# A recurrent stage taken apart: convolution and gates among the projection's matmuls, decay and scan among the attention heads

## The chip, the cores and the metric

The kernel runs on the 8 cores of one Trainium2 chip, the same program on each with its own data. The metric is the device time in microseconds of the slowest core.

## The reference, cut to what matters

One layer of a hybrid decoder. Each token is normalised and projected once; the columns of the projection are u and gate of a recurrent unit (512 each) and q, k, v of attention (8 heads of 64). The change touches the order of the recurrent unit and of what runs beside it.

```python
def lru_group(u, gate, conv_prev, h0, ...):
    uc, new_conv = causal_depthwise_conv(u, conv_prev, conv_w, conv_b)      # width 4
    r = sigmoid(block_diag(uc, w_a, b_a)); i = sigmoid(block_diag(uc, w_x, b_x))
    log_a = -8.0 * r * softplus(-lam); a = exp(log_a)
    bx = sqrt(-expm1(2.0 * log_a)) * (i * uc)
    h_t = a_t * h_{t-1} + bx_t                                              # scan over tokens
    return h * gelu(gate), new_conv, h[:, -1]

# attention: every head over keys at distances 0..128 step 1, 0..512 step 4, 0..2048 step 16
# merge: y = concat(rmsnorm(y_lru), rmsnorm(y_attn)) @ w_out;  x = x + y
# then:  x = x + swiglu(rmsnorm(x));  final rmsnorm
```

There are 4 prompts of 8192 tokens and 32 decode samples of 4 tokens.

## The kernel before

Each core has half of one prompt (4096 own tokens) and 4 decode samples, and it first runs the recurrent unit over the 4096 tokens before its own half (the halo), since the scan's state and the last 2048 keys and values come from there. Tokens go in slices of 512. There are three parts.

*Halo phase, 8 slices.* Slices 0 to 3 need u alone, slices 4 to 7 also k and v. Beside it the FFN weights are converted from f32 to bf16 through SBUF into scratch tensors (`ffn_convert`): 32 pieces of gate and up weights, 22 of down weights, each a load by SyncE's queue, a cast (even pieces on VectorE, odd ones on ScalarE), a store by GpSimd's queue. Two buffers take turns, and all stores write under one key, so that each waits for the one before it. A piece is issued each time a hook is called. Before, `stage_L` has 12 hooks: 4 in the convolution and gates, 4 in the exponentials, 4 in the scan.

*Own phase, 8 slices.* `stage_A` normalises four blocks of 128 tokens and transposes them, then projects chunk by chunk (8 matmuls of 128x512 each) into PSUM banks 0 to 3 in turn: 4 chunks of u (copied out by ScalarE), 4 of gate (GELU on ScalarE), 4 of q and 4 of k (copied by VectorE), 4 of v (ScalarE). K and V go to scratch tensors in DRAM by GpSimd's queue. In slices 4 to 7 k and v go to the window outputs as well. `stage_L` then runs the recurrent unit: for each of 4 chunks of 128 channels a convolution (4 VectorE instructions), a bf16 copy (ScalarE), two block-diagonal matmuls into the single banks 4 and 5, two sigmoids; then 4 exponentials; then for each chunk square and square root (ScalarE), two products, the scan, a copy of the state and the product with the GELU (VectorE). `stage_B` loads K and V back and runs 8 heads; a head's masked exponentials feed the products with V, and `FIN` divides by the sum: a reciprocal on one partition of VectorE, a matmul that spreads it, a product. `stage_C` is output projection and FFN, with its weights streamed by SyncE.

*Decode samples* come last and are not touched.

The order on each engine is the order in which the program is written. A small scheduler derives the semaphore waits from keys for buffers, and `S.barrier()` makes the next instruction of every engine, and SyncE's next DMA, wait for the last one of all engines and for all DMAs issued before. Before, a barrier stands between `stage_L` and `stage_B` and on both sides of `stage_C`. `ovl` is one large SBUF tensor in which the stages lay out their buffers; the profile shows its name for nearly all of them. L428 is the helper that issues every DMA.

ScalarE evaluates GELU, sigmoid, exponential, square root and SiLU with tables that have to be loaded; the instructions ACT_TABLE_LOAD in the profile are put in by the compiler where the function asks for another table than the one there.

## Time and profile before

| what | value |
|---|---|
| two timed runs | 4423.4 and 4512.3 us, median 4467.85 us |
| profiled execution | 4414.5 us, span of its slowest core 4412.9 us |
| spans of the 8 cores | 4384.8 to 4412.9 us, granted clock 0.737 to 0.742 |
| busy | TensorE 57%, weight loads 30%, VectorE 33%, ScalarE 25% of the span |
| halo phase | up to 765.35 us |
| an own slice | about 420 to 434 us from one `stage_C` to the next |
| of it, slice 1 | projection 1211.8 to 1249.2, recurrent stage to 1282.2, attention to 1407.2 us |
| spacing of a slice's reciprocals (one a head) | 12.3 to 13.9 us, most 13.6 us |

The page describes one execution on the slowest core. Busy time is instructions at work; the granted clock is TensorE's, as a share of 2.4 GHz. A timeline row gives the start, the time taken, the engine, the line of the kernel, output and inputs, how many instructions were merged, and in brackets how long the engine was idle before and what released it. All times are from the start of the span.

### The profile page before, as it was taken

Reading aid. Unit: us, or ns where it says so; the run is one execution under the profiler, and the core shown is the slowest. Engines: PE = TensorE matmul, PEld = TensorE weight load, DVE = VectorE, ACT = ScalarE, POOL = GpSimd, SP = SyncE. Lnnn points to the kernel's source line nnn. Section 1 sums busy time; section 2 is a strip of 40 time slices with the busy share of each in tenths; the row PEclk is TensorE's granted clock in tenths of the full one; section 3 lists DMA queues with packets and bytes.
Section 4 is the critical chain, followed back from the end, with each engine's and each line's share of the span. In section 5 each row is a group of like instructions: output and inputs, shape, how many; then the busy total and the mean of one; then the engine's idle time right before and its main releaser. Section 6 shows DMA issues by size and latency. Waiting matters only on the chain.

```text
span 4412.9 us, 42418 instructions; the slowest of 8 cores (4384.8 to 4412.9 us)
## 1 busy us (share of the span) xinstructions
PE 2520.6 (57%) x12862; PEld 1303.8 (30%) x12862; DVE 1469.4 (33%) x2386; ACT 1120.2 (25%) x1856; POOL 136.0 (3%) x207
## 2 busy tenths in 40 slices
PE   0211344468556854695468556846774676477654
PEld 0100111253224323332333233324322432253232
DVE  1233445352144214412431353135313421352131
ACT  1333344322132113212321232132212221322121
POOL 1011000000000000000000000000000000000000
PEclk9755666668866976697579757975796588758865
DMA  5354421203421432152115212511251125103445
GB/s 146 108 156 149 143 79 39 73 10 108 150 64 33 119 116 64 34 153 91 55 51 168 78 55 70 170 58 55 81 167 48 54 92 166 62 32 103 146 154 159
DMA packets 202279, 425.56 MB, mean 96 GB/s; under 512 B 29926, under 2 KB 55910, under 8 KB 201034
## 3 DMA queue, kind: packets, MB, share of 16 engines
q1 hardware_dynamic: 184714, 367.49, 26.8%
q0 software_dynamic: 17344, 55.36, 3.8%
q8 instruction: 110, 1.80, 0.2%
q14 instruction: 111, 0.91, 0.1%
HBM read 367.44 MB, written 55.32 MB: 96 GB/s over the span
## 4 chain that ended last, share of the span: by engine, by line
PE 45%; DMA 18%; DVE 16%; ACT 9%; issue 7%; SPq 3%; DVEq 0%; ACTq 0%; POOL 0%; POOLq 0%
PE psum L933 7%; PE psum L936 7%; PE psum L601 6%; DMA ovl<-wd_s 6%; DVE ovl L844 5%; PE psum L831 5%; PE psum L954 4%; PE psum L816 3%; PE psum L846 3%; SPq L428 2%; PE psum L898 2%; DMA ovl<-Vscr 2%; DMA wu_s<-ovl 2%; DMA wg_s<-ovl 2%; ACT ovl L572 2%
## 5 line engine op out<-in xcount | busy, mean ns | idle before, releaser
L582 PE MATMUL psum<-ident_b,ovl 128*128 128x128 bf16 (+1 forms) x520 | 64.3, 301 | 676.3 <-DVE ovl L577 647.5
L954 PE MATMUL psum<-ovl 128*128 128x512 bf16 (+1 forms) x1452 | 367.3, 396 | 133.6 <-DMA ovl<-wd_s 70.7
L601 PE MATMUL psum<-ovl,w_in_bf 128*128 128x512 bf16 (+1 forms) x1536 | 345.8, 389 | 62.4 <-ACT u_extA L622 28.7
L933 PE MATMUL psum<-ovl 128*128 128x512 bf16 (+1 forms) x1584 | 354.0, 366 | 29.0 <-DMA ovl<-wg_s 16.7
L936 PE MATMUL psum<-ovl 128*128 128x512 bf16 (+1 forms) x1584 | 346.8, 361 | 8.2 <-DMA ovl<-wu_s 8.2
L940 DVE TENSOR_TENSOR ovl<-ovl,psum 128x512 bf16<-128x512 f32 (+1 forms) x198 | 124.8, 630 | 572.8 <-PE psum L936 552.8
L821 ACT ACTIVATE ovl<-psum 128x512 bf16<-128x512 f32 x256 | 149.5, 598 | 611.5 <-PE psum L816 484.8
L844 DVE RECIPROCAL ovl<-psum 1x512 f32<-1x512 f32 x64 | 214.7, 3355 | 151.2 <-PE psum L838 151.2
L582 PEld LDWEIGHTS psum<-ident_b,ovl 128*128 128x128 bf16 (+1 forms) x520 | 49.2, 136 | 695.3 <-issue 695.3
L846 PE MATMUL psum<-ovl,ones_f 1*64 1x512 f32 x128 | 121.1, 1046 | 231.6 <-DVE ovl L844 231.6
L831 PE MATMUL psum<-ovl 128*65 128x128 bf16 x1024 | 232.0, 488 | 18.8 <-DMA ovl<-Vscr 14.4
L954 PEld LDWEIGHTS psum<-ovl 128*128 128x128 bf16 (+1 forms) x1452 | 130.6, 99 | 369.5 <-issue 265.2
L939 ACT ACTIVATE ovl<-psum 128x512 f32<-128x512 f32 (+1 forms) x198 | 109.0, 551 | 510.8 <-PE psum L933 510.7
L601 PEld LDWEIGHTS psum<-ovl,w_in_bf 128*128 128x128 bf16 x1536 | 149.1, 104 | 258.5 <-issue 117.0
L933 PEld LDWEIGHTS psum<-ovl 128*128 128x128 bf16 x1584 | 146.3, 100 | 204.1 <-issue 45.5
L831 PEld LDWEIGHTS psum<-ovl 128*65 128x65 bf16 x1024 | 194.3, 238 | 41.5 <-issue 41.5
L936 PEld LDWEIGHTS psum<-ovl 128*128 128x128 bf16 x1584 | 146.4, 100 | 182.6 <-issue 21.8
L786 PE MATMUL psum<-qT,ovl 64*128 64x128 bf16 x512 | 65.8, 307 | 230.8 <-DMA ovl<-Kscr 230.8
L960 DVE TENSOR_TENSOR ovl<-psum,ovl 128x1024 f32<-128x1024 f32 (+1 forms) x33 | 40.3, 1221 | 408.9 <-PE psum L954 408.9
L816 PE MATMUL psum<-qT,ovl 64*128 64x128 bf16 x1280 | 172.2, 294 | 0.0
L822 DVE TENSOR_TENSOR ovl<-ovl,mxa 128x512 bf16<-128x512 bf16 x256 | 108.7, 425 | 174.2 <-ACT ovl L821 170.9
L816 PEld LDWEIGHTS psum<-qT,ovl 64*128 64x128 bf16 x1280 | 137.0, 123 | 98.5 <-issue 98.5
(193 smaller groups left out, 3075.7 us busy)
## 6 DMA issues: line engine op xcount, KB each, us to landing
ovl<-wd_s SPq DMA_DIRECT2D x374, 256.0 KB, 3.3
ovl<-wg_s SPq DMA_DIRECT2D x198, 256.0 KB, 2.7
ovl<-wu_s SPq DMA_DIRECT2D x198, 256.0 KB, 2.7
ovl<-xs SPq DMA_DIRECT2D x96, 512.0 KB, 3.9
ovl<-Vscr SPq DMA_DIRECT2D x40, 650.0 KB, 12.0
ovl<-Kscr SPq DMA_DIRECT2D x32, 640.0 KB, 8.2
o_y<-ovl POOLq DMA_DIRECT2D x32, 512.0 KB, 3.2
ovl<-w_gate SPq DMA_DIRECT2D x16, 704.0 KB, 5.6
```

The costliest lines, as they stand in the source:

```text
L582: S.pe(lambda e, kc=kc, b=b, pv=pv: e.transpose(pv[:, kc * 128: kc * 128 + bs], xnb[b][0:bs, kc * 128:(kc + 1) * 128], ident_b[0:bs, 0:bs] ...
L601: S.pe(lambda e, kc=kc, pb=pb: e.matmul(bank(pb)[:, 0:NT], lhsT=w_in_bf[:, kc, col0:col0 + 128], rhs=xnT[:, kc, 0:NT], start=(kc == 0), st ...
L816: S.pe(lambda e, kcol=kcol, out=out: e.matmul(out, lhsT=kh[:, kcol:kcol + 509:4], rhs=qh[:, r:SUB:4], start=True, stop=True), reads=[("KT" ...
L821: S.act(lambda e: e.activation(out=Ex[r][:, :], in_=bank(bx_), func=AF.Exp, scale=0.125), reads=pk(bx_), writes=[("Ex", r)])
L831: S.pe(lambda e, kb=kb: e.matmul(bank(ob)[0:65, r:SUB:4], lhsT=V4x[:, 5 * r + kb, hs], rhs=Ex[r][:, (kb - 1) * 128:kb * 128], start=False, ...
L844: S.dve(lambda e: e.reciprocal(out=rz[64:65, 0:SUB], in_=bank(ob)[64:65, 0:SUB]), reads=pk(ob), writes=["rz"])
L846: S.pe(lambda e: e.matmul(bank(7)[0:64, 0:SUB], lhsT=ones_f[64:65, 0:64], rhs=rz[64:65, 0:SUB], start=True, stop=True), reads=["rz", "ones ...
L933: S.pe(lambda e, kc=kc, rb=rb, pg=pg: e.matmul(bank(pg)[:, 0:NT], lhsT=wgr[rb][:, kc, :], rhs=xn2T[:, kc, 0:NT], start=(kc == 0), stop=(kc ...
L936: S.pe(lambda e, kc=kc, rb=rb, pg=pg: e.matmul(bank(pg + 1)[:, 0:NT], lhsT=wur[rb][:, kc, :], rhs=xn2T[:, kc, 0:NT], start=(kc == 0), stop ...
L939: S.act(lambda e, pg=pg, sgb=sgb: e.activation(out=sgb[:, 0:NT], in_=bank(pg)[:, 0:NT], func=AF.Silu), reads=pk(pg), writes=[("sg", f % 2)])
L940: S.dve(lambda e, f=f, pg=pg, sgb=sgb: e.tensor_tensor(out=hmid[:, f, 0:NT], in0=sgb[:, 0:NT], in1=bank(pg + 1)[:, 0:NT], op=ALU.mult), re ...
L954: S.pe(lambda e, f=f, ts=ts, half=half, pb=pb, rb=rb: e.matmul(bank(pb)[0:bs, :], lhsT=hmid[:, f, ts], rhs=wdr[rb][:, half * 512:(half + 1 ...
```

## The change

`stage_L` is replaced by three functions. `L1_pre(c, ub)` is the convolution and the bf16 copy of chunk c, `L1_post(c, ub)` its two matmuls and two sigmoids, and `L2_gen` is a generator of 9 steps: an exponential each (4), scan work of a chunk each (4), and the copy of the last three columns of u (1).

In `stage_A` the four `L1_pre` follow the u chunks. In own slices one `L1_post` follows each gate chunk; in the halo the four `L1_post` follow `L1_pre`, ahead of k and v. In own slices `L2_gen` is advanced by a hook that `stage_B` calls twice a head, so that the steps fall into heads 0 to 4, and the barrier stands between projection and attention. In the halo each step of `L2_gen` issues one conversion piece. The buffers of the recurrent unit get a fixed place at 58 KB of `ovl`, and those of the conversion move to the middle. All arithmetic stays the same.

```diff
+                if not smp:
+                    for c in range(4):
+                        L1_pre(c, ub)
                 if mode == "own":
                     for c in range(4):
...
                         fm_proj(512 + c * 128, ev)
+                        if not smp:
+                            L1_post(c, ub)
...
+                elif not smp:
+                    for c in range(4):
+                        L1_post(c, ub)
...
-        def stage_L(own, last=False, ub=0, hook=None):
+        def L1_pre(c, ub):
+            S.dve(lambda e: e.tensor_scalar(out=uc[:, c, :], in0=u_ext[:, c, 3:3 + SUB], scalar1=cw[:, c, 3:4], scalar2=cb[:, c:c + 1], op0=ALU.mult, op1=ALU.add),
...
+            S.act(lambda e: e.activation(out=ucb[:, c, :], in_=uc[:, c, :], func=AF.Copy), reads=[("uc", c)], writes=[("ucb", c)])
+
+        def L1_post(c, ub):
...
+            S.act(lambda e: e.activation(out=rr[:, c, :], in_=bank(4)[:, 0:SUB], func=AF.Sigmoid, bias=b_a[:, c:c + 1], scale=1.0), reads=pk(4) + ["b_a"], writes=[("rr", c)])
...
+        def L2_gen(own, last=False, ub=0):
...
             for c in range(4):
...
+                yield
...
             QK1(0); X1(0)
             for h in range(NH):
                 QKx(h, 0); Xx(h, 0); QKx(h, 1); Xx(h, 1)
+                if hook:
+                    hook()
                 PV1(h)
                 QKx(h, 2); Xx(h, 2); QKx(h, 3); Xx(h, 3); XF(h)
+                if hook:
+                    hook()
                 if h + 1 < NH:
                     QK1(h + 1); X1(h + 1)
...
-            stage_L(own=False, ub=s % 2, hook=lambda: next(cgen, None))
+            for _ in L2_gen(False, ub=s % 2):
+                next(cgen, None)
...
-            stage_L(own=True, last=(s == NSUB - 1), ub=s % 2)
             S.barrier()
...
-            stage_B(s)
+            l2 = L2_gen(True, last=(s == NSUB - 1), ub=s % 2)
+            stage_B(s, hook=lambda: next(l2, None))
+            for _ in l2:
+                pass
             S.barrier()
```

Three places in the order of the engines show it. First ScalarE in the projection of an own slice, as it was before: L622 copies u, L628 is the GELU, L647 copies v, L698 is the bf16 copy, L703 and L705 are the sigmoids.

```order
L622 ACTIVATE u_extA<-psum 128x512 x4
L628 ACTIVATE gg<-psum 128x512 x4
L647 ACTIVATE ovl<-psum 128x8x64 x4
L698 ACTIVATE ovl<-ovl 128x512
L703 ACTIVATE ovl<-psum,b_a 128x512
L705 ACTIVATE ovl<-psum,b_x 128x512
```

And the same place now (L624 copies u, L711 is the bf16 copy, L633 the GELU, L718 and L719 the sigmoids, L657 copies v):

```order
L624 ACTIVATE u_extA<-psum 128x512 x4
L711 ACTIVATE ovl<-ovl 128x512 x4
L633 ACTIVATE gg<-psum 128x512
L718 ACTIVATE ovl<-psum,b_a 128x512
L719 ACTIVATE ovl<-psum,b_x 128x512
L633 ACTIVATE gg<-psum 128x512
L718 ACTIVATE ovl<-psum,b_a 128x512
L719 ACTIVATE ovl<-psum,b_x 128x512
```

The sigmoids of a chunk stand between two GELUs, and all four bf16 copies stand ahead of the first one.

TensorE at that place now (L603 is the projection, L716 and L717 are the gate matmuls, L612 projects v):

```order
L603 MATMUL psum<-ovl,w_in_bf 128x512 x8
L716 MATMUL psum<-ovl,Wa_bd 128x512
L717 MATMUL psum<-ovl,Wx_bd 128x512
L603 MATMUL psum<-ovl,w_in_bf 128x512 x64
L612 MATMUL psum<-w_in_bf,ovl 128x512 x32
```

The matmuls of q and k (x64) and of v stand behind the last gate matmuls.

VectorE in the third head of an own slice now: L836 masks the spaced scores, L840 the far ones and L807 the next head's near ones; L735 to L741 are one chunk of the scan; L858 is the reciprocal. Before, the rows of the scan were not there.

```order
L836 TENSOR_TENSOR ovl<-ovl,mxa 128x512 x2
L840 TENSOR_TENSOR ovl<-ovl,mxf 128x512
L735 TENSOR_TENSOR ovl<-ovl 128x512
L736 TENSOR_TENSOR ovl<-ovl 128x512
L737 SCALAR_TENSOR_TENSOR ovl<-ovl,hstate 128x512
L739 COPY hstate<-ovl 128x1
L741 TENSOR_TENSOR ylru<-ovl,gg 128x512
L807 TENSOR_TENSOR ovl<-ovl,m1 128x512 x2
L858 RECIPROCAL ovl<-psum 1x512
```

A second chunk stands in the same head ahead of the first of these rows, and the fourth head has two more.

## Rows read from the trace of the kernel before

**Rows 1.** Table by stretches, core 2: TensorE, weight loads, VectorE, ScalarE, GpSimd, clock, DMA.
```profile
1249.00:1282.00 33.00, 3.62 (x8) 0.54 (x8) 18.60 (x29) 18.76 (x28) 0.76 (x1) 0.57 0.05 17
```

**Rows 2.** Timeline, own slice 1, projection: start us, us, engine, line.
```profile
1211.84 3.57 PE L601 MATMUL psum<-ovl,w_in_bf 128*128 128x512 bf16 x8 [0.94 <-DVE ovl L584]
...
1214.78 15.55 PE L601 MATMUL psum<-ovl,w_in_bf 128*128 128x512 bf16 x69
...
1220.92 0.60 ACT L622 ACTIVATE u_extB<-psum 128x512 f32<-128x512 f32 x1 [1.13 <-PE psum L601]
...
1229.57 0.69 DVE L633 CAST qT<-psum 128x512 bf16<-128x512 f32 x1 [17.88 <-PE psum L601]
```

**Rows 3.** Timeline, own slice 1, last evacuations and LRU stage.
```profile
1242.55 0.54 DVE L691 TENSOR_SCALAR ovl<-u_extB,cw,cb 128x512 f32<-128x512 f32 x1
...
1245.58 0.54 DVE L691 TENSOR_SCALAR ovl<-u_extB,cw,cb 128x512 f32<-128x512 f32 x1
...
1248.55 0.60 ACT L647 ACTIVATE ovl<-psum 128x512 bf16<-128x512 f32 x1 [1.13 <-PE psum L610]
...
1254.17 0.69 ACT L703 ACTIVATE ovl<-psum,b_a 128x512 f32<-128x512 f32 x1 [0.82 <-PE psum L699]
1254.76 0.68 ACT L705 ACTIVATE ovl<-psum,b_x 128x512 f32<-128x512 f32 x1
...
1264.43 0.61 ACT L719 ACTIVATE ovl<-ovl 128x512 f32<-128x512 f32 x1
1265.12 1.28 ACT L720 ACT_TABLE_LOAD   x1
1266.41 0.72 ACT L720 ACTIVATE ovl<-ovl,one_t 128x512 f32<-128x512 f32 x1
...
1267.24 0.69 DVE L721 TENSOR_TENSOR ovl<-ovl 128x512 f32<-128x512 f32 x1 [12.51 <-ACT ovl L720]
...
1270.89 0.68 DVE L721 TENSOR_TENSOR ovl<-ovl 128x512 f32<-128x512 f32 x1
...
1282.16 2.86 SPq L428 DMA_DIRECT2D ovl<-Kscr  x4
```

**Rows 4.** Timeline, own slice 5: last copy of the projection, first K load.
```profile
2948.81 0.69 DVE L668 COPY ovl<-psum 128x512 f32<-128x512 f32 x1 [2.17 <-DMA o_kwin<-ovl]
...
2986.39 3.05 SPq L428 DMA_DIRECT2D ovl<-Kscr  x4
```

**Rows 5.** Timeline, slice 1, and DMA issues (KB each, median us to landing): the V store.
```profile
1249.77 0.76 POOL L428 DMA_DIRECT2D Vscr<-ovl  x1 [2.67 <-ACT ovl L698]
...
Vscr<-ovl POOLq DMA_DIRECT2D x12, 520.0 KB, 3.8
```

**Rows 6.** Timeline, slice 1, one head of attention.
```profile
1337.77 1.35 PE L816 MATMUL psum<-qT,ovl 64*128 64x128 bf16 x10
...
1338.67 1.19 ACT L821 ACTIVATE ovl<-psum 128x512 bf16<-128x512 f32 x2 [8.69 <-PE psum L816]
...
1346.00 3.35 DVE L844 RECIPROCAL ovl<-psum 1x512 f32<-1x512 f32 x1 [1.88 <-PE psum L838]
```

**Rows 7.** Timeline, GpSimd's DMA issues: stores of gate and up, then of down weights.
```profile
276.24 1.08 POOL L428 DMA_DIRECT2D wg_s<-ovl  x1 [24.33 <-DVE ovl L695]
...
345.73 1.17 POOL L428 DMA_DIRECT2D wu_s<-ovl  x1 [5.82 <-DMA wu_s<-ovl]
...
471.22 0.54 POOL L428 DMA_DIRECT2D wd_s<-ovl  x1 [24.54 <-ACT ovl L698]
...
519.04 0.54 POOL L428 DMA_DIRECT2D wd_s<-ovl  x1 [3.53 <-DMA wd_s<-ovl]
```

**Rows 8.** Timeline, halo phase: first and last step of one normalisation, end of the phase.
```profile
156.92 1.05 ACT L572 ACTIVATE ovl<-ovl 128x1024 bf16<-128x1024 f32 x1
...
172.14 0.29 ACT L574 ACTIVATE ssq<-ssq,eps_t 128x1 f32<-128x1 f32 x1
...
765.35 0.23 DVE L1117 TENSOR_SCALAR hstate<-hstate,flag_t 128x4 f32<-128x4 f32 x1 [0.45 <-DVE u_extA L732]
```

More of the change, by code:

```diff
@@ L505, in build_nc @@
         HW = DFF // 2
-        cv_f = [ov_top(16896, [128, HW]), ov_top(16896 - 5632, [128, HW])]
-        cv_b = [ov_top(16896 - 11264, [128, HW], BF16), ov_top(16896 - 11264 - 2816, [128, HW], BF16)]
+        CVB = (OVL * 2 - 36 * 1024) if os.environ.get("KCV", "mid") == "mid" else 16896
+        cv_f = [ov_top(CVB, [128, HW]), ov_top(CVB - 5632, [128, HW])]
+        cv_b = [ov_top(CVB - 11264, [128, HW], BF16), ov_top(CVB - 11264 - 2816, [128, HW], BF16)]
+        L_OFF = 58 * 1024 // 2
         def ffn_convert():
@@ new lines, in L_bufs @@
+        def L_bufs():
+            ovl_pos[0] = L_OFF
+            d = {}
+            d["uc"] = ov([128, 4, SUB])
+            d["ucb"] = ov([128, 4, SUB], BF16)
+            d["rr"] = ov([128, 4, SUB])
+            d["ii"] = ov([128, 4, SUB])
+            d["tmp"] = [ov([128, SUB]), ov([128, SUB])]
+            d["hb"] = [ov([128, SUB]), ov([128, SUB])]
+            return d
+        def L1_pre(c, ub):
+            d = L_bufs()
+            uc, ucb = d["uc"], d["ucb"]
+            u_ext = u_ext2[ub]
+            S.dve(lambda e: e.tensor_scalar(out=uc[:, c, :], in0=u_ext[:, c, 3:3 + SUB], scalar1=cw[:, c, 3:4], scalar2=cb[:, c:c + 1], op0=ALU.mult, op1=ALU.add),
+                  reads=[("u_ext", ub, c), ("u_carry", ub), "cb"] + CWK, writes=[("uc", c)])
+            for j in (2, 1, 0):
+                S.dve(lambda e, j=j: e.scalar_tensor_tensor(out=uc[:, c, :], in0=u_ext[:, c, j:j + SUB], scalar=cw[:, c, j:j + 1], in1=uc[:, c, :], op0=ALU.mult, op1=ALU.add),
+                      reads=[("u_ext", ub, c), ("u_carry", ub), ("uc", c)] + CWK, writes=[("uc", c)])
+            S.act(lambda e: e.activation(out=ucb[:, c, :], in_=uc[:, c, :], func=AF.Copy), reads=[("uc", c)], writes=[("ucb", c)])
@@ new lines, in L1_post @@
+        def L1_post(c, ub):
+            d = L_bufs()
+            ucb, rr, ii = d["ucb"], d["rr"], d["ii"]
+            S.pe(lambda e: e.matmul(bank(4)[:, 0:SUB], lhsT=Wa_bd[:, c, :], rhs=ucb[:, c, :], start=True, stop=True), reads=[("ucb", c), "Wa_bd"], writes=pk(4))
+            S.pe(lambda e: e.matmul(bank(5)[:, 0:SUB], lhsT=Wx_bd[:, c, :], rhs=ucb[:, c, :], start=True, stop=True), reads=[("ucb", c), "Wx_bd"], writes=pk(5))
+            S.act(lambda e: e.activation(out=rr[:, c, :], in_=bank(4)[:, 0:SUB], func=AF.Sigmoid, bias=b_a[:, c:c + 1], scale=1.0), reads=pk(4) + ["b_a"], writes=[("rr", c)])
+            S.act(lambda e: e.activation(out=ii[:, c, :], in_=bank(5)[:, 0:SUB], func=AF.Sigmoid, bias=b_x[:, c:c + 1], scale=1.0), reads=pk(5) + ["b_x"], writes=[("ii", c)])
@@ L714, in stage_L @@
+        def L2_gen(own, last=False, ub=0):
+            d = L_bufs()
+            uc, rr, ii, tmp, hb = d["uc"], d["rr"], d["ii"], d["tmp"], d["hb"]
+            u_ext = u_ext2[ub]
+            for c in range(4):
+                S.act(lambda e, c=c: e.activation(out=rr[:, c, :], in_=rr[:, c, :], func=AF.Exp, scale=cvec[:, c:c + 1]), reads=[("rr", c), "cvec"], writes=[("rr", c)])
+                yield
             for c in range(4):
@@ L733, in stage_L @@
                   reads=[("u_ext", ub, c) for c in range(4)], writes=[("u_carry", 1 - ub)])
+            yield
         def finalize_head(h, ob, NTq, otmp, rz):
```

35 lines of the change are left out of this document (2 added, 33 removed).

## The prediction, made before the changed kernel ran

> **What bounds the kernel now.** I read the page first (TensorE is busy a little over half of the span, so the question is what it waits for), then the core list (all eight cores alike, so any core will do), then the table by stretches, and then the timeline of one own slice and of the halo phase. Three things are to be seen.
>
> In an own slice the projection keeps TensorE full until the last V evacuation starts at 1248.55. Then come 33 us in which TensorE works 3.62 us [rows 1]: VectorE's convolution, ScalarE's gates, the decay and the scan follow each other, and SyncE issues the first K load at 1282.16, behind the barrier [rows 3]. That stage is what the change takes away as a stage. In slices 4 to 7 the window stores make VectorE late, so the hole is longer: 2949.50 to 2986.39 in slice 5, 36.9 us [rows 4].
>
> In attention every head is one serial chain: scores, exponentials, masks, products with V, reciprocal, spread, next head. From a head's first score matmul to its reciprocal it is 8.23 us (1337.77 to 1346.00) [rows 6], and VectorE's queue is in order: the reciprocal stands behind whatever was put ahead of it.
>
> In the halo phase the FFN weights are converted beside the LRU stage. Every store to the scratch tensors waits for the store before: ten intervals in 69.49 us, so 6.95 us a piece for gate and up weights, and eleven in 47.82, so 4.35 us, for down weights [rows 7]. A cast needs the buffer of the store two pieces earlier, and it blocks its engine's queue meanwhile. This chain, not TensorE, sets the first halo cycles.
>
> **Own slices, part by part.** *Removed:* 1249.15 (end of the last V evacuation) to 1282.16, 33.0 us in slices 0 to 3 [rows 3], 36.9 in 4 to 7 [rows 4].
>
> *Uncovered:* the barrier now stands right behind the projection, and it waits for the V store, which the stage hid. That is issued at 1249.77 and lands 3.8 us later (median) [rows 5]: 4.4 us behind the evacuation; in slices 4 to 7 the store is issued about 1.2 us behind the last VectorE copy, so 5.0.
>
> *Gates inside the projection.* Convolution: the fourth u evacuation starts at 1220.92 and the first Q one, five chunks later, at 1229.57, so a chunk of the projection is 1.73 us [rows 2] and the first u evacuation ends at about 1216.3. A convolution chunk takes 3.03 us (1242.55 to 1245.58), so the fourth is done at 1228.4 and its copy on ScalarE at about 1229.2. All four copies stand ahead of the first GELU in ScalarE's queue. After that each chunk needs GELU, sigmoid, sigmoid, and the two functions load different tables: a load takes 1.28 and comes without a gap (0.61 us from 1264.43, load at 1265.12, next function at 1266.41) [rows 3]. A chunk is 1.28 + 0.60 + 1.28 + 0.59 + 0.68 (start to start of the two sigmoids, and the second one) + 0.2 of gaps = 4.6 us. TensorE could do its part in 1.73 + 0.4 to 1.2, but the gate matmuls use single banks 4 and 5, so those of a chunk wait for the sigmoids of the chunk before, and the Q projection is queued behind them. It can start when the third chunk's sigmoids are read, 1229.2 + 3 x 4.6 = 1243.0, and two matmuls more: 1243.5. Before it started at about 1227.7 (first Q evacuation at 1229.57 less 1.73 and 0.15) [rows 2]. **Shift 15.8 us**, and everything behind it (Q, K, V, their stores) is shifted with it. TensorE arrives with gaps behind it, as at 1211.84, where the first eight matmuls took 3.57 us against the 1.73 of later ones [rows 2]: +1.8. Bounds for the part: 8 us (if sigmoid's table also served GELU, a pair that the trace shows only in the order GELU, then sigmoid, three loads would go with 3.9 us, and the copies may come sooner) to 18.
>
> *Scan inside attention.* Nine steps, two hooks a head. The four exponentials (0.7 us each) fall in head 0, which waits for V tiles, and head 1, where ScalarE has a gap of about 1 us: taken as nothing, up to 1 us. The last step, a small copy, is nothing. Heads 2 and 3 take two scan chunks each. On ScalarE a chunk is square 0.61, load 1.28, square root 0.72, load 1.28 back to the exponential; on VectorE 3.65 us (1267.24 to 1270.89) [rows 3]. From the head's first score matmul: first two exponentials end at 2.1 (1338.67 less 1337.77, plus 1.19) [rows 6]; square root ends 4.8; exponentials three to five from 6.1 to 7.9; second square root ends 10.6; VectorE's second chunk 10.7 to 14.4; two masks of the next head to 15.3; reciprocal at 15.35 against 8.23. **7.1 us a head, 14.2 a slice.** The cover that VectorE's idle time seems to give does not help, since the chunk waits for the square root and the reciprocal waits for the chunk. Bounds: 7 us (if half of it hides behind the V products) to 20.
>
> Sum of a slice: 0 to 3, -33.0 + 4.4 + 15.8 + 1.8 + 14.2 = +3.2; 4 to 7, -36.9 + 5.0 + 15.8 + 1.8 + 14.2 = -0.1. Eight slices: **+12**.
>
> The Trainium skill, "ScalarE: Activation LUTs", section "Table sets: the hidden batching unit", says that calls are to be batched by table set, which speaks against this change; its section "What ACT_TABLE_LOAD costs" prices a switch at about 2.66 us, a load of 1283 ns and a drain of 1380 ns. The trace agrees with the load (1.28 us) and shows no drain beside it [rows 3].
>
> **Halo phase.** Hooks per slice fall from 12 to 9, and convolution and gates (which carried 4 of the 12 pieces) now stand with no piece in them, behind the scan and ahead of the next normalisation. Blocks: normalising four blocks, 156.92 to 172.43 on ScalarE [rows 8], 15.5, plus one new table load, since a sigmoid now precedes its square root: 16.8. Convolution 12.1. Tail behind it, last copy, load and four sigmoid pairs passing through single banks (about 1.6 us each): 8.2, and 7.0 to the last gate matmul. A scan stage with 9 large pieces: first store after about 4, seven store intervals of 6.95, last cast 1.1: 53.8. Cycle 53.8 + 12.1 + 8.2 + 16.8 = 91; with eight pieces 85. From halo slice 4 on K and V come behind the gates: 8 x 1.73 + 1.8 + 0.8 = 16.4 more, 1.2 less of tail. Mixed pieces: 50.9 + 12.1 + 7.0 + 16.4 + 16.8 = 103.2. Nine small pieces: 35.3 + the same 52.3 = 87.6. One piece, nothing left to normalise: 19.0 + 35.5 = 54.5. Last scan 19.2. The first gates end at 172.4: 172.4 + 16.8 + 85 + 91 + 91 + 103.2 + 87.6 + 87.6 + 54.5 + 19.2 = 808.3. The phase ends at 765.35 now [rows 8]: **+43**. Bounds: +12 if pieces find time elsewhere, +55.
>
> **The sum.** +12 + 43 = +55. The profiled execution has 4414.5 us (span 4412.9), so 4470; of the two timed runs one, 4423.4, lies beside it, and the median is pulled up by the other, 4512.3. I add to 4423.4: **4478**, 1.2% more. About 2% (88 us) is what a measurement of this kernel can tell from no change, so the forecast is no change that can be told, on the slow side.
>
> **Rivals.**
> *Slower, by TensorE's clock.* If the gaps among the gates leave Q, K and V at 1.2 GHz, 12 projections cost 3.57 instead of 1.73 us [rows 2]: 22 a slice less the 1.8 counted, 8 x 20.3 = +162, 4640. It decides from 33 us in all on, that is if three of the twelve stay slow. For it: the clock was granted at 0.57 in the LRU stage [rows 1]. Against: after the gaps ahead of 1211.84 it rose within the first chunk. 0.07.
> *Slower, by dearer switches.* If every switch cost a second load's length where it is on the path (8 in the projection, 3 in each of two heads), 14 x 1.28 x 8 = +143, 4621. The rows show no gap beside the load. 0.02. By the page's drain it would be 14 x 1.38 x 8 = +155, an estimate.
> *Faster, as cover.* If gates and scans vanish beside TensorE's and VectorE's waits: -28.6 x 4 - 31.9 x 4 + 43 = -199, 4224. For it: 33 us hold only 3.62 of TensorE [rows 1]. Against: the in-order queues above. Only part of it is needed for -2%. 0.06 for all of this side.
> *Halo phase nearly free.* +12 + 12: 4447. 0.15.
> *Attention takes the scan at half the price:* 4478 - 57 = 4421. 0.12.
> *More than counted in heads 2 and 3 or in the halo phase:* +20 a head pair, +55: 4536. 0.13.
> The forecast itself has 0.45.
>
> **Range.** 4395 to 4590 holds the forecast and its unknown costs on both sides and leaves out cover, slow clock and dear switches. Faster 0.06; slower 0.26 (0.09 for the first two rivals, 0.13 for the last, 0.04 from the forecast's own upper end); no change 0.68.
>
> **What would show it.** In the projection: table loads between GELU and sigmoid, four of each a slice; first Q evacuation about 16 us later counted from the first u matmul; K loads issued some 5 us behind the last V evacuation. In attention: the third and fourth reciprocals of a slice about 7 us later than their neighbours' spacing of 13.6. In the halo phase: ScalarE's normalisation behind the gates, and its end near 808. Wrong would be: a Q projection that starts on time, reciprocals evenly spaced, or TensorE's clock low through Q, K and V.

## The result and the profile after

The changed kernel takes **4447.8 us** (median of 34 runs, 4430.4 to 4593.0), the kernel before 4421.4 (33 runs, 4406.3 to 4599.8). The ratio is 1.0059, 95% interval 1.0044 to 1.0073: 26 us slower, which counts as no change at 2%. The forecast was 4478, +55. In some executions the cores of one die are granted a lower clock and take some per cent longer; the ratios and their intervals leave out those in which this is marked, the times in us are medians over all runs, and in the profiled execution of the changed kernel, where cores 0 to 3 had the lower clock, the rows come from core 4 where nothing else is said. The list of cores:

```profile
core 3: 4480.3 us, clock 0.713
core 4: 4422.1 us, clock 0.737
...
die 0 (median of its cores): 4464.8 us, clock 0.718
die 1 (median of its cores): 4433.6 us, clock 0.737
```

**Gate chain.** Timeline of ScalarE in own slice 1, fourth u evacuation to the second chunk's sigmoids, the stretch that answers to [rows 2]:

```profile
1264.82 0.60 ACT L624 ACTIVATE u_extB<-psum 128x512 f32<-128x512 f32 x1 [1.13 <-PE psum L603]
...
1271.66 0.63 ACT L711 ACTIVATE ovl<-ovl 128x512 bf16<-128x512 f32 x1 [2.39 <-DVE ovl L709]
1272.31 1.28 ACT L633 ACT_TABLE_LOAD   x1
1273.60 0.60 ACT L633 ACTIVATE gg<-psum 128x512 bf16<-128x512 f32 x1
1274.21 1.28 ACT L718 ACT_TABLE_LOAD   x1
1275.51 0.69 ACT L718 ACTIVATE ovl<-psum,b_a 128x512 f32<-128x512 f32 x1
1276.09 0.68 ACT L719 ACTIVATE ovl<-psum,b_x 128x512 f32<-128x512 f32 x1
1276.79 1.28 ACT L633 ACT_TABLE_LOAD   x1
```

TensorE in the same stretch, with VectorE's first Q evacuation:

```profile
1276.34 0.59 PE L716 MATMUL psum<-ovl,Wa_bd 128*128 128x512 bf16 x1 [7.73 <-ACT ovl L718]
1276.92 0.58 PE L717 MATMUL psum<-ovl,Wx_bd 128*128 128x512 bf16 x1
1277.30 3.62 PE L603 MATMUL psum<-ovl,w_in_bf 128*128 128x512 bf16 x8
...
1281.62 1.89 PE L603 MATMUL psum<-ovl,w_in_bf 128*128 128x512 bf16 x8
1285.31 0.38 PE L716 MATMUL psum<-ovl,Wa_bd 128*128 128x512 bf16 x1 [1.80 <-ACT ovl L718]
...
1288.10 0.69 DVE L640 CAST qT<-psum 128x512 bf16<-128x512 f32 x1 [16.53 <-PE psum L603]
```

The last copy stands ahead of the first GELU, and a chunk has two table loads without gaps: 1272.31 to 1276.79, 4.48 us. TensorE waits 7.73 us for the first sigmoid. The last gate matmuls stand ahead of Q and wait for the third chunk's sigmoids (1285.31). Fourth u to first Q evacuation is 23.3 us here and was 8.65 [rows 2]. The first 7.5 of the 23.3 pass until the fourth bf16 copy is done (1264.82 to 1272.29), behind VectorE's convolution.

**Store, load, heads.** The last V evacuation, GpSimd's V store and the K load, which answer to [rows 3, 5], and the first five reciprocals of the slice, which answer to [rows 6], with two rows of the third head, its first spaced score matmuls (L830) and its second square root (L734):

```profile
1307.08 0.60 ACT L657 ACTIVATE ovl<-psum 128x512 bf16<-128x512 f32 x1 [1.13 <-PE psum L612]
...
1308.24 0.76 POOL L428 DMA_DIRECT2D Vscr<-ovl  x1 [0.55 <-ACT ovl L657]
...
1312.82 1.99 SPq L428 DMA_DIRECT2D ovl<-Kscr  x4
...
1333.78 3.36 DVE L858 RECIPROCAL ovl<-psum 1x512 f32<-1x512 f32 x1 [3.73 <-PE psum L852]
1346.84 3.35 DVE L858 RECIPROCAL ovl<-psum 1x512 f32<-1x512 f32 x1 [0.73 <-PE psum L852]
1352.21 1.34 PE L830 MATMUL psum<-qT,ovl 64*128 64x128 bf16 x10
...
1361.68 0.72 ACT L734 ACTIVATE ovl<-ovl,one_t 128x512 f32<-128x512 f32 x1
...
1366.93 3.35 DVE L858 RECIPROCAL ovl<-psum 1x512 f32<-1x512 f32 x1
1386.97 3.35 DVE L858 RECIPROCAL ovl<-psum 1x512 f32<-1x512 f32 x1
1400.73 3.35 DVE L858 RECIPROCAL ovl<-psum 1x512 f32<-1x512 f32 x1 [2.03 <-PE psum L852]
```

The stage of 33 us between evacuation and load has shrunk to 5.1. The third and fourth reciprocals follow at 20.1 and 20.0 us instead of 13.7, and no idle time stands ahead of them: VectorE comes straight from the scan.

**Halo phase.** GpSimd's weight stores on core 3 and the phase's last step, which answer to [rows 7, 8]:

```profile
333.34 1.08 POOL L428 DMA_DIRECT2D wu_s<-ovl  x1 [3.31 <-DVE ovl L706]
371.14 1.09 POOL L428 DMA_DIRECT2D wu_s<-ovl  x1 [36.72 <-ACT ovl L726]
...
811.51 0.23 DVE L1136 TENSOR_SCALAR hstate<-hstate,flag_t 128x4 f32<-128x4 f32 x1 [0.66 <-DVE u_extA L745]
```

For 37.8 us no weight store is issued: this is the stretch of convolution, gates and normalisation, in which no conversion piece stands now. Cores 4 to 6 show the same 37.7 to 37.8, and 25.1 to 25.3 at that place before. Core 4 has six such gaps, three of 38 to 40 us and three of 51 to 54; before it had three of 25 and one of 38. So the last weight store is issued at 739 us and was issued at 586.

Next, where the time went, by marks in the timelines: for each stretch the mean over eight own slices on cores 4, 5 and 6, and for the halo phase's end the mean of all eight cores. Columns: fourth u to first Q evacuation; on to the end of the last of V; on to the K load; on to the first reciprocal; first to eighth reciprocal; the sum, with 7 us up to the next stage; end of the halo phase. The names below the first two are experiments.

```
                u..Q  ..V end  ..K load  ..1st rec  ..8th rec   sum   halo end
before           8.6     24.6      35.0       22.9       94.3  192.4     760.9
changed         24.3     24.4       5.6       22.4      106.0  189.7     809.0
x1_halo_old     24.2     24.8       5.3       23.6      107.1  191.9     765.2
x2_own_old       8.6     24.4      34.9       24.0       94.1  192.9     807.8
x5_halo12       24.2     24.6       5.8       22.3      106.5  190.3     764.5
x9_copy_late    27.3     24.9       5.4       21.3      106.5  192.3     813.8
x10_grouped     20.6     24.3       5.4       21.5      106.5  185.2     812.2
x6_noswitch     19.7     24.3       5.2       21.2      101.0  178.1     811.4
x3_gates_late    8.6     26.3       5.3       21.5      105.8  174.3     811.9
x4_scan_wait    24.3     24.4       5.6       23.2       94.2  178.6     809.5
x7_all_three     8.6     26.6       5.5       23.8       94.3  165.8     762.9
x8_scan_in_v     8.6     30.6       9.1       21.6       94.0  170.9     761.8
```

The halo phase costs 48.1 us, the eight own slices give back 8 x 2.7 = 22: +26, the measured difference.

K load to first reciprocal lies between 21.2 and 24.0 us, also among versions that don't touch it, so differences of a microsecond there say nothing.

### The profile page after: what moved, and what is told of

It is laid out like the page before. It is cut to its first block, busy times and chain, and to the rows that moved or that the text cites. A ratio compares the mean times of both kernels' runs of the same rounds, so it can differ in the third digit from the quotient of the medians.

```text
span 4480.3 us, 42506 instructions; the slowest of 8 cores (4403.8 to 4480.3 us)
## 1 busy us (share of the span) xinstructions
PE 2634.0 (59%) x12862; PEld 1324.1 (30%) x12862; DVE 1467.1 (33%) x2386; ACT 1255.3 (28%) x1959; POOL 135.7 (3%) x207
## 4 chain that ended last, share of the span: by engine, by line
PE 45%; DVE 17%; DMA 16%; ACT 10%; issue 9%; SPq 2%; DVEq 0%; ACTq 0%; POOL 0%; POOLq 0%
PE psum L951 8%; PE psum L954 8%; PE psum L972 5%; DVE ovl L858 5%; PE psum L603 5%; DMA ovl<-wd_s 4%; PE psum L845 3%; PE psum L830 3%; PE psum L860 3%; DVE ovl L709 2%; PE psum L916 2%; PE psum L612 2%; DMA wg_s<-ovl 2%; SPq L428 2%; DMA ovl<-Vscr 2%
## 5 line engine op out<-in xcount | busy, mean ns | idle before, releaser
L972 PE MATMUL psum<-ovl 128*128 128x512 bf16 (+1 forms) x1452 | 396.0, 424 | 114.5 <-DMA ovl<-wd_s 53.8
L603 PE MATMUL psum<-ovl,w_in_bf 128*128 128x512 bf16 (+1 forms) x1536 | 382.5, 413 | 16.8 <-DVE ovl L586 15.7
L951 PE MATMUL psum<-ovl 128*128 128x512 bf16 (+1 forms) x1584 | 377.6, 384 | 22.8 <-ACT ovl L942 11.0
L954 PE MATMUL psum<-ovl 128*128 128x512 bf16 (+1 forms) x1584 | 371.5, 379 | 7.5 <-DMA ovl<-wu_s 7.5
L716 PE MATMUL psum<-ovl,Wa_bd 128*128 128x512 bf16 x64 | 32.9, 513 | 408.5 <-ACT ovl L711 243.6
L858 DVE RECIPROCAL ovl<-psum 1x512 f32<-1x512 f32 x64 | 214.7, 3355 | 101.9 <-PE psum L852 101.3
L603 PEld LDWEIGHTS psum<-ovl,w_in_bf 128*128 128x128 bf16 x1536 | 155.7, 108 | 230.9 <-issue 126.0
L951 PEld LDWEIGHTS psum<-ovl 128*128 128x128 bf16 x1584 | 151.6, 104 | 215.3 <-issue 114.1
L954 PEld LDWEIGHTS psum<-ovl 128*128 128x128 bf16 x1584 | 152.0, 103 | 200.4 <-issue 98.8
L981 ACT ACTIVATE ovl<-ovl 128x1024 bf16<-128x1024 f32 (+1 forms) x33 | 34.9, 1056 | 518.3 <-DVE ssq L980 518.3
L830 PE MATMUL psum<-qT,ovl 64*128 64x128 bf16 x1280 | 172.2, 294 | 0.0
L830 PEld LDWEIGHTS psum<-qT,ovl 64*128 64x128 bf16 x1280 | 137.0, 123 | 96.3 <-issue 96.2
```

The source lines that it names most:

```text
L603: S.pe(lambda e, kc=kc, pb=pb: e.matmul(bank(pb)[:, 0:NT], lhsT=w_in_bf[:, kc, col0:col0 + 128], rhs=xnT[:, kc, 0:NT], start=(kc == 0), st ...
L830: S.pe(lambda e, kcol=kcol, out=out: e.matmul(out, lhsT=kh[:, kcol:kcol + 509:4], rhs=qh[:, r:SUB:4], start=True, stop=True), reads=[("KT" ...
L858: S.dve(lambda e: e.reciprocal(out=rz[64:65, 0:SUB], in_=bank(ob)[64:65, 0:SUB]), reads=pk(ob), writes=["rz"])
L951: S.pe(lambda e, kc=kc, rb=rb, pg=pg: e.matmul(bank(pg)[:, 0:NT], lhsT=wgr[rb][:, kc, :], rhs=xn2T[:, kc, 0:NT], start=(kc == 0), stop=(kc ...
L954: S.pe(lambda e, kc=kc, rb=rb, pg=pg: e.matmul(bank(pg + 1)[:, 0:NT], lhsT=wur[rb][:, kc, :], rhs=xn2T[:, kc, 0:NT], start=(kc == 0), stop ...
L972: S.pe(lambda e, f=f, ts=ts, half=half, pb=pb, rb=rb: e.matmul(bank(pb)[0:bs, :], lhsT=hmid[:, f, ts], rhs=wdr[rb][:, half * 512:(half + 1 ...
```

## The experiments

**The two halves.** x1_halo_old keeps the changed own slices under the halo loop of before. With `l1=False` the halo's `stage_A` leaves out convolution and gates, which the loop issues:

```diff
-                if not smp:
+                if not smp and l1:
                     for c in range(4):
                         L1_pre(c, ub)
...
-                elif not smp:
+                elif not smp and l1:
...
-            for _ in L2_gen(False, ub=s % 2):
-                next(cgen, None)
+            for c in range(4):
+                L1_pre(c, s % 2)
+                L1_post(c, s % 2)
+                next(cgen, None)
+            for j, _ in enumerate(L2_gen(False, ub=s % 2)):
+                if j < 8:
+                    next(cgen, None)
```

> Eight own slices as in the changed kernel, eight halo slices in the order of the kernel before (convolution, gates and scan of a slice beside the next slice's front, a conversion piece behind each of 12 pieces). Theory A, read from the two traces: the halo order costs 46 us and the own slices give back 25, and the two add up. Then this kernel ends its halo phase near 765 us (not 811) and takes about 4421 - 25 = 4396 us, ratio 0.994 to the kernel before. Rival B, the forecast's terms: the own slices cost 12 us, so 4433, ratio 1.003. Rival C: the own slices' gain in the trace is one chip's spread and not of the order: 4421, ratio 1.000. Below 0.9965 is A alone, above 1.0015 is B.

Measured: 4413.2 us (14 runs), ratio 0.9991, interval 0.9958 to 1.0023. That excludes A's 0.994 and, narrowly, B's 1.003, and leaves C: the own slices are somewhere between 18 us won and 10 us lost. In the profile they sum to 191.9 us, 0.5 under before. Of the 2.2 by which that is more than in the changed kernel, 1.2 lies in the K and V loads (23.6 against 22.4).

x2_own_old has the LRU stage whole again, ahead of the own slices' barrier, and the changed halo loop:

```diff
-                if not smp:
+                if not smp and mode != "own":
                     for c in range(4):
                         L1_pre(c, ub)
...
-                        if not smp:
-                            L1_post(c, ub)
...
+            for c in range(4):
+                L1_pre(c, s % 2)
+                L1_post(c, s % 2)
+            for _ in L2_gen(True, last=(s == NSUB - 1), ub=s % 2):
+                pass
             S.barrier()
...
-            l2 = L2_gen(True, last=(s == NSUB - 1), ub=s % 2)
-            stage_B(s, hook=lambda: next(l2, None))
-            for _ in l2:
-                pass
+            stage_B(s)
```

> The other half: halo slices as in the changed kernel, the LRU stage of the eight own slices whole behind the projection and ahead of the barrier, as in the kernel before. Theory A: the whole of the loss is the halo's, 4421 + 46 = 4467 us, ratio 1.010, halo end near 811 us, and slower than the changed kernel by about 20 us. Rival B, the forecast's terms: 4421 + 43 = 4464 us but then the changed kernel's own slices would be no gain over this one (equal within 5 us or this one faster). Rival C: part of the 46 us is given back later (the conversions end earlier or the clock recovers), so under 4450, ratio under 1.0065.

Measured: 4467.1 us, ratio 1.0114 (1.0085 to 1.0142), halo end 807.8. A holds: the loss is the halo's, none of it is given back later, and the own slices gain over this kernel. The two ratios, 1.0114 and 1.0059, differ by 24 us, with their intervals by 10 to 38; rival B had at most 5.

**The halo's missing pieces.** x5_halo12 has the serial order of the change and a conversion piece behind each convolution chunk (`hk` is the hook, which the halo slices pass in, the first one too):

```diff
                     for c in range(4):
                         L1_pre(c, ub)
+                        if hk:
+                            hk()
...
-            for _ in L2_gen(False, ub=s % 2):
-                next(cgen, None)
+            for j, _ in enumerate(L2_gen(False, ub=s % 2)):
+                if j < 8:
+                    next(cgen, None)
```

> The changed kernel with 12 conversion pieces a halo slice again: one behind each convolution chunk of the next front, eight in the scan. To be read at the end of the halo phase, which was 762 us on average in the kernel before, and 804 to 811 in the changed kernel. Theory A: the store chain (6.95 and 4.35 us a piece, 54 pieces) is the clock of the first halo slices, and what the new order costs is that convolution and gates stand with no piece beside them (12 us a slice for six slices); with four pieces there the chain runs through them, and most comes back: 765 to 780. Rival B: the convolution's ScalarE copies and the gates queue behind the casts that wait for stores, so the pieces only move and the end stays at 800 to 811. Rival C: casts ahead of the gates delay TensorE and the end gets later, over 815.

Measured: halo end 764.5 us, 44.5 of the 48.1 back. The time is 4431.9 us over three runs, the fastest 4406.8, too few for a ratio. The last weight store is issued at 548 us on core 4. The gap between weight stores around a normalisation, on core 5:

```profile
360.09 1.49 POOL L428 DMA_DIRECT2D wu_s<-ovl  x1 [3.83 <-DVE rstd L578]
378.23 1.08 POOL L428 DMA_DIRECT2D wu_s<-ovl  x1 [16.65 <-ACT ovl L539]
```

18.1 us instead of 37.8. Theory A holds, and more sharply than stated: convolution and gates behind the scan cost nearly nothing. What cost was that the store chain stood still beside them.

**What holds Q up.** x9_copy_late moves only the copies, each directly ahead of its gate matmuls (`L1_copy` is the copy alone, and `L1_pre` leaves it out in own slices):

```diff
-                        L1_pre(c, ub)
+                        L1_pre(c, ub, copy=(mode != "own"))
...
                         fm_proj(512 + c * 128, ev)
                         if not smp:
+                            L1_copy(c)
                             L1_post(c, ub)
```

> The changed kernel with one thing moved in the own slices: the four bf16 copies of the convolution no longer stand ahead of the first GELU on ScalarE, each stands behind its chunk's GELU, directly ahead of its gate matmuls. The two table loads a chunk stay. To be read: the distance from the last u evacuation to the first q evacuation, 23.9 us in the changed kernel, 8.6 without gates there. Theory A: the distance is two waits in a row, the copies' (the first GELU has to wait for the fourth convolution chunk, 3.03 us each on VectorE: 7 us) and then four chunks of ScalarE's chain at 4.5 us; with the copies out of the way the first GELU starts some 6 us earlier and a chunk takes 4.49 + 0.6: distance 20 us, a slice 4 us shorter, 4448 - 32 = 4416 us, ratio 0.999. Rival B, the forecast's account (the chain is the chunks' ScalarE time alone): 2 us later instead, distance 26 us, ratio 1.009. Rival C: TensorE's clock falls in the waits between chunks and eats what is won: 24 us, no change.

Measured: 4475.4 us, ratio 1.0115 (0.9992 to 1.0238), u to Q 27.3. Of the distances B's 26 came nearest, and A's 20 is refuted. ScalarE's second and third chunk on core 4, with TensorE's projection of the fourth:

```profile
1269.14 1.28 ACT L633 ACT_TABLE_LOAD   x1 [0.79 <-PE psum L603]
1270.44 0.60 ACT L633 ACTIVATE gg<-psum 128x512 bf16<-128x512 f32 x1
1270.93 0.62 ACT L706 ACTIVATE ovl<-ovl 128x512 bf16<-128x512 f32 x1
1272.15 1.28 ACT L725 ACT_TABLE_LOAD   x1 [0.60 <-remote]
...
1275.05 1.28 ACT L633 ACT_TABLE_LOAD   x1 [0.34 <-PE psum L603]
...
1278.41 3.62 PE L603 MATMUL psum<-ovl,w_in_bf 128*128 128x512 bf16 x8
...
1282.11 1.28 ACT L633 ACT_TABLE_LOAD   x1 [1.28 <-PE psum L603]
```

A chunk takes 5.91 us here and 7.06 the next time. ScalarE now waits for TensorE and TensorE for ScalarE in each chunk: for the gate matmul (0.60) and for the next projection (0.34, then 1.28, when its eight matmuls took 3.62 us instead of 1.89). Half of theory A is borne out: on the mean of 24 slices the first GELU starts 3.0 us behind the fourth u instead of 9.3. But from there to Q it takes 24.3 us instead of 14.9, since a chunk takes 6.4 where A had 5.1. So the wait for the fourth copy is a real part of the distance, and early copies pay for it: they let gate matmuls be ready when a sigmoid wants them. Rival C's slow TensorE is there too; how much of the 1.9 us a chunk it costs no run separates.

x10_grouped keeps the copies where they are and puts four GELU chunks ahead of four gate chunks, so two table loads stand there instead of eight:

```diff
                         fm_proj(512 + c * 128, ev)
-                        if not smp:
+                    if not smp:
+                        for c in range(4):
                             L1_post(c, ub)
```

> The changed kernel with the own slices' eight pieces in the gate region in two groups, four GELU chunks and then four gate chunks, all ahead of q; the copies stay ahead of the first GELU. Two table loads a slice there instead of eight. Theory A: three of the four pairs of loads (7.7 us) go, but the first GELU still waits for the fourth copy, and banks still pass through ScalarE: distance from the last u to the first q evacuation 23.9 - 7.7 = 16 us, a slice 7 to 8 us shorter, 4448 - 62 = 4386 us, ratio 0.992. Rival B, by the run with the loads taken away, which won only 4 us of the distance: 20 us, ratio 0.998. Rival C: nothing is won, since TensorE waits 6 us or more for the first banks either way and restarts slowly: 24 us.

Measured: 4480.5 us over four runs, from 4428.9 to 4524.0, so its time settles nothing. The trace does: u to Q 20.6, rival B's 20. The gates on core 4:

```profile
1262.42 0.59 PE L717 MATMUL psum<-ovl,Wa_bd 128*128 128x512 bf16 x1 [5.54 <-ACT ovl L719]
...
1263.94 0.58 PE L717 MATMUL psum<-ovl,Wa_bd 128*128 128x512 bf16 x1 [0.36 <-ACT ovl L719]
...
1266.41 8.94 PE L603 MATMUL psum<-ovl,w_in_bf 128*128 128x512 bf16 x33
...
1269.85 0.69 DVE L641 CAST qT<-psum 128x512 bf16<-128x512 f32 x1 [13.67 <-PE psum L603]
```

The same stretch in the table of windows (TensorE, weight loads, VectorE, ScalarE, GpSimd, clock, DMA):

```profile
1257.00:1266.40 9.40, 3.27 (x6) 0.66 (x7) 0.00 (x0) 8.62 (x13) 0.00 (x0) 0.61 0.00 0
```

Six loads are 7.7 us, and 3.7 came back. Only four of the six were on Q's way: in the changed kernel Q waits for the third chunk's sigmoids, behind six loads, and here it waits behind two, which makes 5.1 us. And Q's start is slow here, 3.4 us from its first matmul (1266.41) to its evacuation against 2.0 in the changed kernel (1286.10 to 1288.10). TensorE, 3.27 us busy in 9.40 at a granted clock of 0.61, does a gate matmul in 0.58 instead of 0.38, each chunk passing through the same two banks.

x6_noswitch takes the loads away altogether, by other functions:

```diff
-func=AF.Gelu_apprx_tanh)
+func=(AF.Gelu_apprx_tanh if smp else AF.Sigmoid))
...
-func=AF.Sqrt, scale=-1.0,
+func=(AF.Square if own else AF.Sqrt), scale=-1.0,
```

> The changed kernel with part of the computation changed: in the own slices the GELU is a sigmoid, and the square root in the scan is a square, so that ScalarE loads no other function table there. Everything else as in the changed kernel. Theory A: the table loads (1.28 us each, two of the 4.49 us a chunk of the gate chain) are on the path: a chunk falls to about 2.2 us, the first q evacuation comes 7 us after where it would be without gates instead of 15.4, and the third and fourth heads cost some 2.5 us less a pair than the 12 they do. So 10 us a slice less: 4448 - 80 = 4368 us, ratio to the kernel before 0.988. Rival B: TensorE's own matmuls for the gates and the wait for banks set the rate, and the loads only fill it: q as late as now, 4440 us, ratio 1.004. Rival C, the price from the forecast: 15.8 us a slice come of the chain in which the loads are 10.2, so 4448 - 82 - 8 x 4 = 4335.

Measured: 4357.4 us, ratio 0.9872 (0.9776 to 0.9967). That excludes B, and leaves A and C. The total is near A's by luck, its parts are not: 4.6 us of the distance (A said 8), 5.0 in the heads (A said 2.5), and 1.6 in the K and V loads, where A had nothing. So the loads are under a third of the projection's shift and 5.0 of the heads' 11.7. What stands on the way in their place, slice 1 on core 4:

```profile
1251.30 0.63 ACT L711 ACTIVATE ovl<-ovl 128x512 bf16<-128x512 f32 x1 [2.40 <-DVE ovl L709]
...
1255.52 3.37 PE L603 MATMUL psum<-ovl,w_in_bf 128*128 128x512 bf16 x8
...
1258.98 0.60 ACT L633 ACTIVATE gg<-psum 128x512 bf16<-128x512 f32 x1 [2.34 <-PE psum L603]
```

The fourth copy ends 8.4 us behind the fourth u (1243.49), since VectorE's convolution is what it waits for, and then the third GELU waits 2.34 us for eight matmuls that take 3.37 us instead of 1.89.

**Gates elsewhere.** x3_gates_late leaves GELU and the copies behind the u chunks and puts each chunk's gates ahead of a k chunk (`L1_copy` as in x9_copy_late):

```diff
                         fm_proj(512 + c * 128, ev)
-                        if not smp:
-                            L1_post(c, ub)
+                    if not smp:
+                        for c in range(4):
+                            L1_copy(c)
...
+                        if mode == "own" and not smp:
+                            L1_post(c, ub)
                         fm_proj(1536 + c * 128, ev)
```

> The changed kernel with the own slices' gates moved: the four bf16 copies stand behind the four GELUs, and a chunk's gate matmuls and sigmoids ahead of each k chunk, behind the q chunks. Theory A: the 15.4 us by which the first q evacuation is late is the chain copy, GELU, two sigmoids on ScalarE (4.49 us a chunk with two table loads), while TensorE waits for banks; with GELUs together and sigmoids together the gate matmuls fit at 2 us a slice or so, table loads fall from eight to two a slice, and a slice gets 11 to 13 us shorter: 4447 - 8 x 12 = 4350 us, ratio to the kernel before 0.984. Rival B: the time was the gates' matmuls and their weights themselves and not the alternation, so moving them moves the wait ahead of k and the time stays near 4440, ratio 1.004. Rival C: TensorE's time between was covered anyway and the V store and K load follow at the same distance, with ScalarE's V evacuations now late: 4400, ratio 0.995.

Measured: **4341.0 us, ratio 0.9821** (0.9774 to 0.9869). Timeline of core 4, TensorE at the gates:

```profile
1257.31 0.38 PE L725 MATMUL psum<-ovl,Wa_bd 128*128 128x512 bf16 x1
1257.53 0.38 PE L726 MATMUL psum<-ovl,Wx_bd 128*128 128x512 bf16 x1
1257.74 1.89 PE L603 MATMUL psum<-ovl,w_in_bf 128*128 128x512 bf16 x8
1259.90 0.38 PE L725 MATMUL psum<-ovl,Wa_bd 128*128 128x512 bf16 x1 [0.27 <-ACT ovl L727]
1260.48 0.38 PE L726 MATMUL psum<-ovl,Wx_bd 128*128 128x512 bf16 x1 [0.20 <-ACT ovl L728]
```

Its longest wait there is 0.27 us. The shift of 15.7 us a slice becomes 1.9 (Q on time, V's end 26.3 instead of 24.4). Theory A, and B and C are outside the interval; a slice gets 15.4 us shorter, more than A's 11 to 13.

**Scan elsewhere.** x4_scan_wait emits exponentials and scan whole between projection and attention, with the barrier's waits of ScalarE and VectorE put behind it:

```diff
             S.barrier()
...
+            pend = {e: S.pending[e] for e in ("act", "dve")}
+            S.pending["act"], S.pending["dve"] = set(), set()
+            for _ in L2_gen(True, last=(s == NSUB - 1), ub=s % 2):
+                pass
+            for e in pend:
+                S.pending[e] |= pend[e]
+            stage_B(s)
```

> The changed kernel with the own slices' exponentials and scan taken out of attention's heads and run whole between the projection's last evacuation and attention's first instruction, on ScalarE and VectorE, while the V store and the K and V loads run. Theory A: heads 3 and 4 (19.2 and 20.1 us against 13.7) fall back to 13.7, and the scan is hidden in the 26 us between the last V evacuation and the first reciprocal but for a part that reaches out of it: in the kernel before exponentials to last add took 27 us. So 12 us a slice come back and 2 to 6 are paid: 4447 - 8 x 8 = 4385 us, ratio 0.992. Rival B: attention's first exponentials and masks queue behind the scan on both engines, so the head start is late by as much as the heads win: 4447, ratio 1.006. Rival C: the scan's chain is the old stage again (27 us plus what it delays): 4447 + 8 x 8 = 4510, ratio 1.02.

Measured: **4378.2 us, ratio 0.9893** (0.9853 to 0.9933). Core 5, slice 1, with the K load and attention's start:

```profile
1305.21 1.28 ACT L726 ACT_TABLE_LOAD   x1
...
1309.72 2.10 SPq L428 DMA_DIRECT2D ovl<-Kscr  x4
...
1318.96 1.09 ACT L805 ACTIVATE ovl<-psum 128x512 bf16<-128x512 f32 x2
...
1325.75 0.68 DVE L741 TENSOR_TENSOR ylru<-ovl,gg 128x512 bf16<-128x512 f32 x1
...
1332.86 3.35 DVE L858 RECIPROCAL ovl<-psum 1x512 f32<-1x512 f32 x1 [0.53 <-PE psum L852]
```

The scan ends 6.4 us before the first reciprocal. The heads are back at 94.2 us, and K load to first reciprocal is 0.8 longer: 11.8 won, 0.8 paid, better than A's 2 to 6 and no more than that stretch varies by itself.

**All of it.** x7_all_three joins the three diffs shown: halo loop of x1_halo_old, gates of x3_gates_late, scan of x4_scan_wait.

> Halo order of the kernel before, gates of the own slices between the k chunks, and exponentials and scan run whole behind the projection's last evacuation. The parts measured one by one: own slices 189.4 us as changed, less 12.5 (gates) and 11.5 (scan) = 165.5, against 194 before: -228 us; halo as before: 0. So 4421 - 228 = 4193 us, ratio 0.948, if they add up. Rival B: with the gates late the sigmoids end only in the k chunks, and the scan waits for ScalarE's copies of V, so it reaches into attention: half of the scan's gain lost, 4240, ratio 0.959. Rival C: the two gains are the same idle time, and only one of them is there: 4290, ratio 0.970.

Measured: **4209.7 us, ratio 0.9529** (0.9455 to 0.9604), slices 165.8 us, as A had them. The parts add up to within 2.6 us a slice (189.7 less 15.4 and 11.1 is 163.2), nearly all of it in K load to first reciprocal. A's 4193 us had started from 194 us a slice; with the table's 192.4 a slice is 26.6 us shorter, and the same sum gives 4421 - 8 x 26.6 = 4208. The time alone would also allow B's 0.959.

x8_scan_in_v puts the exponentials ahead of the v chunks and a scan chunk behind each:

```diff
+                    l2 = L2_gen(True, last=last, ub=ub) if mode == "own" and not smp else None
+                    if l2:
+                        for _ in range(4):
+                            next(l2)
                     for blk in range(nb):
...
+                        if l2:
+                            next(l2)
```

> As the run of all three parts, but the exponentials stand ahead of the v chunks and one scan chunk behind each, so beside TensorE's V matmuls. Theory A: the scan was hidden already in the V store and K load, so nothing is left to win: within 0.3% of the run of all three (0.948). Rival B: the scan leaves attention's start and the first exponentials come sooner by up to 3 us a slice: 24 us less, ratio 0.943. Rival C: the last V evacuations queue behind the square roots and table loads, and V store and K load come later by 4 us a slice: 32 us more, ratio 0.955.

Measured: 4271.3 us, ratio 0.9650 (0.9567 to 0.9734), slower than x7_all_three by 5.1 us a slice in the table. Core 4, slice 1:

```profile
1227.13 0.58 ACT L664 ACTIVATE ovl<-psum 128x512 bf16<-128x512 f32 x1
...
1235.57 0.76 POOL L428 DMA_DIRECT2D Vscr<-ovl  x1 [13.94 <-DVE ovl L753]
```

V is out of PSUM at 1227.7, but the store is issued 7.9 us later, and VectorE released it, not ScalarE. The four small copies of the valid column stand on VectorE behind the scan chunks, and the store needs them. Both queues pay: V's end is 4.0 us later on average than in x7_all_three (30.6 against 26.6), as C had it for ScalarE, and in slices 0 to 3 the K load follows it 12.1 us later instead of 5.1, which is VectorE's.

x11_best is x7_all_three with the halo loop of x5_halo12 instead:

> Gates of the own slices between the k chunks and scan whole behind the projection, as in the run of all three parts (0.953), but the halo phase in the changed kernel's serial order with 12 conversion pieces a slice, four of them behind the convolution chunks. Theory A: the halo end is as early as in the order of the kernel before (767 against 760 us), so this is the same within 0.3%: ratio 0.954. Rival B: with conversions in the convolution part TensorE or ScalarE find a better fit (the mean core of that run alone was 10 us shorter than with the old halo order): ratio 0.951. Rival C: the two interact and the halo end comes at 800: ratio 0.962.

Measured: 4237.6 us over four runs, from 4209.4 to 4266.1; slices 165.6 us, halo end 764.7 us on the mean core. It can't be told from x7_all_three, so A and B stay open; C's halo end of 800 is out.

## Why the prediction missed

It said +55 and +26 came. The mechanisms were there; sizes were off, most of all two terms of the own slices: the scan inside attention, 14.2 us a slice forecast and 11.7 measured, and TensorE's restart, 1.8 forecast and nothing measured. Its steps, one by one:

- *Stage removed, V store uncovered:* -28.6 a slice forecast in slices 0 to 3 (-33.0 + 4.4), -28.3 measured; -31.9 in 4 to 7, -30.3 measured. Together 8 us too hopeful.
- *Gate chain shifts Q by 15.8:* 15.3 in slices 0 to 3 and 15.9 in 4 to 7 measured. Right in its parts too: the fourth copy was put 8.3 us behind the fourth u and ended 7.5 behind it in slice 1 (8.0 on the mean), and ScalarE's 4.48 us a chunk was forecast as 4.6.
- *TensorE restarts with gaps, +1.8:* **not paid, 14 us in all.** The slow matmuls are there (0.59 and 3.62 us at 1276.34 and 1277.30), but inside the second chunk, where TensorE waits for ScalarE anyway. The third chunk takes 1.89 again, and Q's evacuations follow 1.7 us apart (1288.10, 1289.82, 1291.55). The term laid a cost on the path that was covered by the chain it stood beside. With that chain shorter it shows: 1.4 us at Q's start in x10_grouped, 2.34 us of ScalarE's waiting in x6_noswitch.
- *Scan inside attention, 7.1 us a head, 14.2 a slice:* **the mis-sized term, 11.7 measured, 20 us in all.** On the mean of 24 slices the third and fourth reciprocals come 6.5 us later than before, not 7.1, and the other heads give 1.4 back: the fifth follows the fourth after 12.9 us and the sixth the fifth after 13.1, before 13.6 both. Why those two are shorter no run shows. The account of the head, that VectorE's chunk waits for the square root and the reciprocal for the chunk, is what the rows show; the sizes in it were too long. In the third head, counted from its first spaced score matmul (1352.21), the second square root ends at 10.2 us, not 10.6, and the reciprocal starts at 14.7, not 15.35.
- *K and V loads, V projection:* forecast as unchanged, 0.7 us a slice shorter, 6 in all, which is within what the loads vary by.
- *Halo phase, +43:* +48.1 on the mean core, +46 between the rows shown (765.35 and 811.51). The arithmetic of cycles held, each and not only the sum: it puts the end of the gates of slices 1 to 7 at 257, 348, 439, 526, 614, 701 and 773 us, and on core 4 they ended at 259, 351, 443, 529, 615, 704 and 776. x5_halo12 shows the reason: pieces missing beside convolution and gates. The end was forecast as 808.3 and is 809.0 on the mean core. The 5 us over come of the start: 765.35 is core 2's, and the mean core had 760.9.

So the own slices' sum was +12 and came out at -22 (8 - 1 - 14 - 20 - 6 = -33, and a rest of 1 from rounding), the halo 5 over: 55 - 34 + 5 = 26. By timed runs x1_halo_old puts the own slices at +10 to -18 us, and x2_own_old beside the changed kernel at -10 to -38. Both fit -10 to -18; that the table has -22 stays open.

Of the rivals, the clock did not stay low through Q, K and V (Q's chunks of 1.7 us), switches were not dearer (no gap beside 1.28), and "halo phase nearly free" was wrong as to the halo, though its 4447 is the number that came. Cover, given 0.06, was not this change's. x7_all_three comes near its 4224, but by another sum: its own slices give 213 us, where cover had 242, and its halo phase is the old one.

The Trainium skill, "ScalarE: Activation LUTs", section "Table sets: the hidden batching unit", speaks for batching; here that alone (x10_grouped) won 3.7 us of 15.7, and the grouped gates' new place between the k chunks (x3_gates_late) 10.1 more.

## What to carry to other kernels

Work that is moved beside other work must find the cover on every in-order queue that it crosses. Here the same gates cost 15.7 us a slice ahead of Q and 1.9 between the k chunks, and the same scan 11.7 us inside the heads and 0.8 while the loads ran. Before adding a term to a sum, ask whether it lies beside a longer one that is already in it: the restart did. Before counting a saving, count how much of it stands ahead of what is waited for: of x10_grouped's six loads four did. And where background pieces ride on hooks, count the hooks that a new order leaves, and where the stretches without any are: they were 44.5 of the halo's 48.1 us.
